# A decoder trunk: token factors of the first norm applied behind the key and value projection instead of ahead of it

**Trace summary.** The page is one execution under the profiler, slowest core; times in us unless marked ns, Lnnn a source line. Parts: engine busy times, 40 slices in busy tenths (PEclk is TensorE's granted clock), DMA queues, the critical chain, the costliest instruction groups (busy, mean ns, idle before and its releaser), DMA issues.

```text
span 531.7 us, 10153 instructions; the slowest of 8 cores (512.9 to 531.7 us)
## 1 busy us (share of the span) xinstructions
PE 500.9 (94%) x4280; PEld 476.9 (90%) x4280; DVE 280.6 (53%) x503; ACT 170.7 (32%) x289; POOL 146.3 (28%) x171
## 2 busy tenths in 40 slices
PE   0799999999998999999989999999999999999996
PEld 0589999999997999999977888899999989999984
DVE  3873696585435153345564334289643323337893
ACT  4453544353433523232223223111123020005470
POOL 3533131212289686999460000000000000000000
PEclk9999999999998999999996568699999999999999
DMA  8906344544544346543572000160079996898860
GB/s 246 332 8 163 102 133 120 159 118 117 121 112 108 120 125 195 166 147 95 181 147 79 1 2 2 46 233 1 2 247 340 340 316 261 287 294 269 304 233 20
DMA packets 32186, 83.63 MB, mean 157 GB/s; under 512 B 12091, under 2 KB 12091, under 8 KB 32141
## 3 DMA queue, kind: packets, MB, share of 16 engines
q1 hardware_dynamic: 25904, 79.96, 47.8%
q10 hardware_dynamic: 5693, 1.15, 1.2%
q0 software_dynamic: 544, 1.87, 1.1%
HBM read 81.62 MB, written 1.36 MB: 156 GB/s over the span
## 4 chain that ended last, share of the span: by engine, by line
PE 84%; DVE 8%; ACT 3%; DMA 2%; issue 1%; ACTq 1%; SPq 0%; DVEq 0%
PE ps L638 23%; PE ps L1062 13%; PE ps L694 10%; PE ps L999 7%; PE ps L828 3%; PE ps L926 2%; DMA x_in<-in_x_t 2%; PE ps L953 2%; PE ps L1085 2%; PE ps L809 2%; PE ps L1087 2%; PE ps L881 2%; PE ps L966 2%; PE ps L937 2%; PE ps L872 2%; DVE h L1453 1%
## 5 line engine op out<-in xcount | busy, mean ns | idle before, releaser
L638 PE MATMUL ps<-h_hi,w_hi 128*128 128x268 f32 (+1 forms) x384 | 83.1, 298 | 0.5 <-DVE conv_out L1559 0.3
L587 POOL TENSOR_TENSOR w_lo<-ring,w_hi 128x1024 fp32r<-128x1024 f32 x24 | 57.9, 2415 | 84.9 <-ACT w_hi L1110 84.3
L638 PE MATMUL ps<-h_lo,w_hi 128*128 128x268 f32 (+1 forms) x384 | 79.1, 288 | 0.0
L638 PE MATMUL ps<-h_hi,w_lo 128*128 128x268 f32 (+1 forms) x384 | 79.0, 287 | 0.0
L694 PE MATMUL ps<-h_own,ring 128*128 128x66 f32 (+1 forms) x576 | 68.2, 272 | 0.0
L694 PEld LDWEIGHTS ps<-h_own,ring 128*128 128x128 f32 x576 | 67.4, 192 | 0.0
L638 PEld LDWEIGHTS ps<-h_hi,w_hi 128*128 128x128 f32 x384 | 60.6, 191 | 1.0 <-issue 0.4
L638 PEld LDWEIGHTS ps<-h_lo,w_hi 128*128 128x128 f32 x384 | 60.6, 191 | 0.0
L638 PEld LDWEIGHTS ps<-h_hi,w_lo 128*128 128x128 f32 x384 | 60.5, 190 | 0.0
L1559 DVE SCALAR_TENSOR_TENSOR conv_out<-ps,prm,conv_out 128x528 f32<-128x528 f32 x48 | 36.8, 767 | 35.2 <-ACT conv_out L1172 34.1
L1062 PE MATMUL ps<-h_n,late 128*128 128x96 f32 x256 | 28.9, 275 | 0.0
(11 more groups left out here) (304 smaller groups left out, 956.7 us busy)
## 6 DMA issues: line engine op xcount, KB each, us to landing
ring<-in_w_units SPq DMA_DIRECT2D x86, 512.0 KB, 5.7
late<-in_w_units SPq DMA_DIRECT2D x8, 2048.0 KB, 10.3
m_mem<-in_w_units SPq DMA_DIRECT2D x4, 2048.0 KB, 10.5
v_mem<-in_w_units SPq DMA_DIRECT2D x4, 1536.0 KB, 8.6
x_in<-in_x_t SPq DMA_DIRECT2D x4, 528.0 KB, 7.9
x_t_blocks<-tri_solved SPq DMA_DIRECT2D x6, 96.0 KB, 3.4
sel_raw<-in_selects POOLq DMA_DIRECT2D x1, 512.0 KB, 10.5
small_raw<-in_w_small SPq DMA_DIRECT2D x1, 384.0 KB, 11.8
```

Source lines behind the costliest of these rows:

```text
L587: nc.gpsimd.tensor_tensor(w_lo[:, u % 2, :], ring[:, slot, :], w_hi[:, u % 2, :].bitcast(F32), ALU.subtract).then_inc(sem("w_lo"), 1)
L638: mm = nc.tensor.matmul(out[:, half, :], a(s, k), x[:, k, HALO - halo + half * HL:HALO + (half + 1) * HL], start=start and n == 0, stop=st ...
```

**Starting point.**

| what | us |
|---|---|
| median of 3 runs (lowest, highest) | 530.84 (527.85, 531.56) |
| profiled execution, which is also its slowest core's span | 531.7 |
| spans of the 8 cores in it | 512.9 to 531.7 |
| busy in the span: TensorE, VectorE, ScalarE, GpSimd | 500.9, 280.6, 170.7, 146.3 |
| the three kinds of product at L638 | 83.1, 79.1, 79.0 |
| TensorE busy, 0 to 13.3 us, 13.3 to 20, 20 to 25 | 0.00, 5.26, 3.03 |
| VectorE busy, 50 to 100 us, 100 to 150, 150 to 200, 200 to 250 | 35.69, 28.43, 18.53, 23.25 |
| DMA, 10 to 13.3 us, 13.3 to 20, 20 to 25 | 312, 334, 341 GB/s |

**Reference program.**

```python
def rmsnorm(x, g):
    xf = x.astype(jnp.float32)
    y = xf * lax.rsqrt(jnp.mean(xf * xf, axis=-1, keepdims=True) + EPS)
    return (y * g.astype(jnp.float32)).astype(x.dtype)
...
    h_res = jnp.concatenate([meta, x], axis=1)
...
        h = rmsnorm(h_res, norm1_g[l])
        proj = h @ w_in[l]
        (fq, fk, fv, f_logit, gq, gk, gv, b_logit, a_logit, gz, gate_logit) = jnp.split(proj, IN_SPLIT, axis=-1)

        fq = rmsnorm(fq.reshape(B_, L, FOX_HEADS, FOX_HEAD_DIM), fox_q_norm_g[l])
        fk = rmsnorm(fk.reshape(B_, L, FOX_HEADS, FOX_HEAD_DIM), fox_k_norm_g[l])
...
        y_a = fox_attention(fq, fk, fv, log_f).reshape(B_, L, FOX_W) @ w_branch_a[l]

        qkv = jax.nn.silu(causal_dwconv(jnp.concatenate([gq, gk, gv], axis=-1), gdn_conv_w[l]))
...
        o_b = gated_delta_rule(gq, gk, gv, beta, g)
        o_b = rmsnorm(o_b, gdn_norm_g[l]).astype(x.dtype) * jax.nn.silu(gz.reshape(B_, L, GDN_HEADS, GDN_HEAD_DIM))
        y_b = o_b.reshape(B_, L, GDN_W) @ w_branch_b[l]

        gates = jax.nn.sigmoid(gate_logit).reshape(B_, L, N_BRANCH, D)
        mixed = gates[:, :, 0] * y_a + gates[:, :, 1] * y_b
        h_res = h_res + mixed @ w_out[l]

        h = rmsnorm(h_res, norm2_g[l])
        up = causal_dwconv(h @ w_up[l], ffn_conv_w[l])
        u_gate, u_val = jnp.split(up, 2, axis=-1)
        h_res = h_res + (jax.nn.silu(u_gate) * u_val) @ w_down[l]
    return h_res[:, N_META:]
```

**Change tried.** The input is no longer multiplied by the token factors ahead of the projection: `h_hi` and `h_lo` are split from x times the channel gains. The sums over channels come after the logits, and the inverse root (`root1`) is multiplied in by VectorE when a kv unit leaves PSUM (`take`), for the logits in `stat_in`, and for the own tokens in `own_input`. The convolution reads that SBUF copy, `unit_out`, whose halo is zero, so a unit's products have 264 columns in each half, where the convolved ones had 268. The bank is free after `take`. Unit 0 is loaded behind the first quarter of x; parameters and small weights go by ScalarE's queue. The 16 warm-up matmuls are left out. Own steps begin with kv unit 2 and not 1. Tanh writes straight to `k_c` or `v_c`, where VectorE then finishes in place.

```diff
-    steps = [("split", 0), ("split", 1), ("first", 0), ("stat_in", 0)]
+    steps = [("split", 0), ("split", 1), ("first", 0)]
...
             if q == 0:
+                if u == 1:
+                    steps.append(("split", u + 1))
                 if u:
                     steps.append(("take", u - 1))
-                if 1 <= u and u + 1 < len(KV):
+                if u == 1:
+                    steps.append(("stat_in", 0))
+                if 2 <= u and u + 1 < len(KV):
                     steps.append(("split", u + 1))
-            if 1 <= u < len(KV) and (q == 1 or (q == 3 and u % 2)) and len(own) > OWN_LEFT:
+            if 2 <= u < len(KV) and (q == 1 or (q == 3 and u % 2)) and len(own) > OWN_LEFT:
                 own_step()
...
             for i in range(X_PARTS):
                 at = slice(i * KD // X_PARTS, (i + 1) * KD // X_PARTS)
                 sp.dma_start(x_in[:, at, :], x_t[:, at, :]).then_inc(sem(f"x_loaded{i}"), 16)
-            sp.dma_start(small_raw[:], w_small).then_inc(sem("small_loaded"), 16)
-
+                if i == 0:
+                    load_unit(0, 0)
...
             for u in range(len(KV)):
                 pool.wait_ge(sem("w_hi"), u + 1)
                 slot = PLACE[("kv", u)][0]
                 nc.gpsimd.tensor_tensor(w_lo[:, u % 2, :], ring[:, slot, :], w_hi[:, u % 2, :].bitcast(F32),
                                         ALU.subtract).then_inc(sem("w_lo"), 1)
-                if u == 1:
-                    for k in range(1, KD, 2):
-                        input_low(pool, nc.gpsimd, k)
+                if u == 0:
+                    pool.wait_ge(sem(f"x_loaded{X_PARTS - 1}"), 16)
+                    pool.dma_start(cst[:], consts).then_inc(sem("const_loaded"), 16)
+                    pool.dma_start(sel_raw[:], selects).then_inc(sem("selects_loaded"), 16)
...
+            def input_sums():
+
+                pe.wait_ge(sem("ones"), 1)
+                pe.wait_ge(sem("n1_added"), KD)
+                for half in range(2):
+                    nc.tensor.matmul(pair(2)[:, half, :], ones[:], root1[:, half * HL:(half + 1) * HL],
+                                     start=True, stop=True).then_inc(sem("n1_sum"), 1)
+
             def first(_):
 
-                pe.wait_ge(sem("ones"), 1)
-                for half in range(2):
-                    pe.wait_ge(sem("n1_added"), 2 * KD - 1 + half)
-                    nc.tensor.matmul(pair(0)[:, half, :], ones[:], root1[:, half * HL:(half + 1) * HL],
-                                     start=True, stop=True).then_inc(sem("n1_sum"), 1)
-
-                pe.wait_ge(sem("w_hi"), 1)
-                for _ in range(WARM):
-                    nc.tensor.matmul(ps[:, 4, :], w_hi[:, 0, 0:P], w_hi[:, 0, 0:512], start=True, stop=True)
-
                 pe.wait_ge(sem("small_lo"), 1)
-                pe.wait_ge(sem("pads"), 1)
-                pe.wait_ge(sem("w_lo"), 1)
-                for k in range(KD):
-                    pe.wait_ge(sem(f"n1_lo{k % 2}"), k // 2 + 1)
-                    logits = split_products(pair(SIDE, R_END), SMALL_PARTS, 0, k, k == 0, k == KD - 1)
-                    if k == KD - 1:
-                        logits.then_inc(SIDE_READY, 1)
-                    mm = split_products(wide_pair(0), UNIT_PARTS, 0, k, k == 0, k == KD - 1, HALO)
+                for step in range(KD + UNIT_BEHIND):
+                    if step < KD:
+                        pe.wait_ge(sem("n1_lo"), step + 1)
+                        logits = split_products(pair(SIDE, R_END), SMALL_PARTS, 0, step, step == 0, step == KD - 1)
+                        if step == KD - 1:
+                            logits.then_inc(SIDE_READY, 1)
+                    k = step - UNIT_BEHIND
+                    if k == 0:
+                        pe.wait_ge(sem("w_lo"), 1)
+                    if k >= 0:
+                        mm = split_products(pair(0), UNIT_PARTS, 0, k, k == 0, k == KD - 1)
+                    if step == KD:
+                        input_sums()
                 mm.then_inc(sem("kv_done"), 1)
...
-                    out, halo = (wide_pair(u % 2), HALO) if u in GDN_OF else (pair(u % 2), 0)
-                    mm = split_products(out, UNIT_PARTS, u % 2, k, k == 0, k == KD - 1, halo)
+                    mm = split_products(pair(u % 2), UNIT_PARTS, u % 2, k, k == 0, k == KD - 1)
...
+                if i == 0:
+                    pe.wait_ge(sem("h_own"), 1)
...
             def first(_):
+                act.dma_start(prm[:], params).then_inc(sem("params_loaded"), 16)
+                act.dma_start(small_raw[:], w_small).then_inc(sem("small_loaded"), 16)
                 act.wait_ge(sem("ones"), 1)
                 nc.scalar.activation(root1[:, 0:1], ones[:, 0:1], ACT.Sqrt)
+                act.wait_ge(sem("params_loaded"), 16)
                 for k in range(KD):
                     if k % (KD // X_PARTS) == 0:
                         act.wait_ge(sem(f"x_loaded{k * X_PARTS // KD}"), 16)
+                    nc.scalar.activation(h_hi[:, k, :], x_in[:, k, :], ACT.Copy, scale=param("norm1", k)
+                                         ).then_inc(sem("n1_hi"), 1)
                     if k >= 2:
-                        act.wait_ge(sem("n1_added"), 2 * (k - 1))
+                        act.wait_ge(sem("n1_added"), k - 1)
                     nc.scalar.activation(sq[:, k % 2, :], x_in[:, k, :], ACT.Square).then_inc(sem("n1_sq"), 1)
-                act.wait_ge(sem("small_loaded"), 16)
-                nc.scalar.copy(small_hi[:], small_raw[:]).then_inc(sem("small_hi"), 1)
-                split(0)
-                act.wait_ge(sem("params_loaded"), 16)
+                    if k == 0:
+                        act.wait_ge(sem("small_loaded"), 16)
+                        nc.scalar.copy(small_hi[:], small_raw[:]).then_inc(sem("small_hi"), 1)
+                    if k == 1:
+                        split(0)
+                split(1)
                 for half in range(2):
                     act.wait_ge(sem("n1_sum"), half + 1)
-                    nc.scalar.activation(root1[:, half * HL:(half + 1) * HL], pair(0)[:, half, :], ACT.Sqrt,
+                    nc.scalar.activation(root1[:, half * HL:(half + 1) * HL], pair(2)[:, half, :], ACT.Sqrt,
                                          bias=param("eps"), scale=1.0 / D).then_inc(sem("n1_rooted"), 1)
-                split(1)
-                for k in range(KD):
-                    act.wait_ge(sem("n1_h"), k + 1)
-                    nc.scalar.copy(h_own[:, k, :], h32[:, k % 2, QI0:])
-                    nc.scalar.copy(h_hi[:, k, HALO:], h32[:, k % 2, :]).then_inc(sem("n1_hi"), 1)
                 act.wait_ge(sem("selects_loaded"), 16)
                 nc.scalar.copy(sel_r[:], sel_raw[:]).then_inc(sem("selects"), 1)
...
             def take(u):
-                what, j = KV[u]
-                act.wait_ge(sem("kv_done"), u + 1)
-                if u in GDN_OF:
-
-                    b = GDN_OF[u]
-                    if b == 0:
-                        act.wait_ge(sem("taps_halved"), 1)
-                    if b >= 2:
-                        act.wait_ge(sem("woven"), b - 1)
-                    nc.scalar.activation(halves(conv_out[:, b % 2, :]), wide_pair(u % 2)[:, :, HALO:], ACT.Copy,
-                                         scale=param("gdn_taps", b * GDN_TAPS + GDN_TAPS - 1)).then_inc(sem("first_tap"), 1)
+                if u not in GDN_OF:
                     return
-                if what == "fk":
-                    dst = fk[:, j, :]
-                else:
-                    dst = fv_in[:, j % 2, :]
-                    if j >= 2:
-                        act.wait_ge(SIDE_READY, SIDE_NO[("turn_v", j - 2)] + 1)
-                nc.scalar.copy(halves(dst), pair(u % 2)).then_inc(sem("taken"), 1)
+                b = GDN_OF[u]
+                wait_taken(act, u)
+                if b == 0:
+                    act.wait_ge(sem("taps_halved"), 1)
+                if b >= 2:
+                    act.wait_ge(sem("woven"), b - 1)
+                nc.scalar.activation(conv_out[:, b % 2, :], unit_out[:, u % 2, HALO:], ACT.Copy,
+                                     scale=param("gdn_taps", b * GDN_TAPS + GDN_TAPS - 1)).then_inc(sem("first_tap"), 1)
 
             def silu(b):
                 act.wait_ge(sem("conv"), (b + 1) * (GDN_TAPS - 1))
-                if b:
-                    act.wait_ge(sem("woven"), b)
-                nc.scalar.activation(tanh_out[:], conv_out[:, b % 2, :], ACT.Tanh).then_inc(sem("tanh"), 1)
+                if b == 0:
+                    act.wait_ge(sem("h_own"), 1)
+                if b >= HEADS + LANE_HEADS.start:
+                    act.wait_ge(sem("tri_stored"), 16)
+                nc.scalar.activation((k_c if b < HEADS else v_c)[:, b % HEADS, :], conv_out[:, b % 2, :], ACT.Tanh
+                                     ).then_inc(sem("tanh"), 1)
...
             def first(_):
 
-                nc.vector.memset(h_hi[:, :, 0:HALO].bitcast(F32), 0.0)
```

(121 more changed lines are left out.)

16 lines of the change are left out of this document (removed).

**Estimate beforehand.** TensorE, busy for 94% of the span, was taken as the bound, so its stream's start and halts count. The sum was 530.8 - 15.5 (start) - 1 (columns) + 1 (waits), about 515.5 us, range 508 to 523.

**After the run.** Slower: a run takes 2.2% more time than it did.

The changed kernel takes 544.03 us (median of 4 runs), the kernel before 531.2 us in the same comparison. The ratio is 1.0224 with an interval of 1.0151 to 1.0297: slower and clear of the noise, where 515.5 us had been forecast. Some executions of these kernels had a die at a lower granted clock and took longer; they count in the medians, and the ratios leave them out. The profiled execution has a span of 544.6 us on its slowest core, 526.9 to 544.6 us over the eight.

What follows compares the result with a forecast made beforehand.

Steps and rivals of the forecast that it cites:

- The four columns fewer in each product: Kv projection on TensorE: four columns fewer of 268 in two thirds of 241 us of products, at most 2.4 us, counted as 1 us.
- The gain at the start: Input stage: root and reciprocal leave the path, so the first unit ends at about 21 to 22 us, gaining 15 to 16 us.
- 2.7 us of transfer: Input loads: unit 0 (512 KB) and small weights (384 KB) come among the last quarter of x, at 334 GB/s.
- The claim that the warm-up products stood in a wait and give nothing: Start on TensorE: leaving out the warm-up products was said to change nothing, as they stood in a wait.
- What was to be hidden behind the second unit: Sums, roots and reciprocals before the first bank is taken: reciprocals near 20 to 24 us, bank needed near 27, just hidden.
- the price of the waits in the projection: VectorE in the projection: new eviction of about 0.77 us per unit and slower taps, 1 us put on such waits.
- VectorE's idle half: VectorE, said to be idle about half the time; set against the added eviction and longer taps.
- Its own row of a v unit: The v rows on VectorE, read as showing that taps from SBUF take at worst 1.12 rather than 0.77 us.
- The strongest way to the other side: Projection: TensorE waits for all added VectorE work, 16 units of 1.85 us, 30 us, about 545 us; slower by over 1% 0.03.

**Why the prediction was wrong.**

**The main cause.** Convolution taps on VectorE that read two operands in SBUF are held up while GpSimd subtracts for `w_lo`, and they lie in the loop that feeds TensorE. With the taps put back to PSUM alone, everything else as changed, the kernel took 528.43 us and not 544.03 us (its taps leave out the token factors and the shift between tokens). With GpSimd's subtraction cut to an eighth of its columns and the taps left in SBUF, the mean of a tap fell from 1141 to 814 ns and the time to 528.05 us. A tap that meets no subtraction takes 0.77 us from either memory; one that began at 59.40 us, within a subtraction from 58.77 to 61.56 us, took 2.74 us and ended 0.58 us behind it. The page "SBUF — State Buffer" of the Trainium skill says, in "Who interferes with whom", that a VectorE instruction with two SBUF inputs contends with a GpSimd instruction that reads SBUF, and that one with at most one SBUF input, outside the 2-port modes, does not. Under "Summary: rules for kernel authors" the same page of the Trainium skill says that the second one to issue is blocked until the first has finished. These traces agree with both, with 2777 ns for the longest tap from SBUF and 770 ns for the longest from PSUM.

**How it reaches TensorE.** Taps end, tanh begins on ScalarE, the next unit's weight cast stands behind it and behind a first tap that waits for the eviction, GpSimd's subtraction stands behind the cast, and the products behind that. The subtraction then meets the next taps. In the longest gap the eviction itself came 10.6 us after its unit's last product, as it stands on VectorE behind work for the gates, which ScalarE had begun late, behind the tanh of stretched taps. TensorE waited 13.4 us for `w_lo` in seven places, three of them over 3 us, where it had waited 0.2 us. From 30 to 265 us it was busy 216.80 us rather than 230.87 us, and behind the gaps it ran for some us at half its clock (granted 0.50 from 61.6 to 65.5 us). In the 60 to 90 us stretch the granted clock was 0.85, where it had been 1.00. The difference in busy time is 14.1 us, and by the granted clocks, as an estimate, some 5 us more are lost (they were 0.98, 0.85 and 0.93 in pieces of 30, 30 and 25 us and 1.00 else, which is 30 x 0.17 + 25 x 0.07 = 6.9 us; before, 0.94 in one piece of 30 us, 1.8 us); less the 7 us gained at the start this makes 12 us, and the last product came 9.2 us later. The four columns fewer in each product, at most 2.4 us, are part of the difference. The span grew by 12.9 us.

**The gain at the start was half right.** That root, reciprocals and normalization leave the path of the first product was right. It was to bring the end of the first unit from 37.4 to 21 or 22 us and brought it to 30.4 us: 7 us and not 15.5. The forecast priced the first unit's weights and the small weights together as 2.7 us of transfer ahead of the last part of x. It left out ScalarE's order: the first cast of x waited for the parameters until 8.11 us, the next cast for the small weights until 11.22 us, and the casts of the other blocks of x stood behind them. The first product began at 13.10 us. Up to 21.3 us pairs of products took 0.44 us rather than 0.24 us, and 1.25 us went on a wait for a low part of x that took VectorE 2.41 us beside GpSimd's first subtraction, where its neighbours took 0.75 us. It also left out TensorE's own work: the 48 pairs of the logits and the first unit make 11.7 us even at 0.24 us, so an end at 21 to 22 us needed a start near 10 us (an estimate from these rows). The claim that the warm-up products stood in a wait and give nothing left this out: before, they ran ahead of the first products, and these then took 0.24 us a pair. No run put them back, so their share stays open. What was to be hidden behind the second unit, the sums, roots and reciprocals, ended at 33.2 us and not near 24 us, and still TensorE did not wait for a bank.

**The step that failed outright** is the price of the waits in the projection. The prediction had the longer taps (1.12 us at worst) and the new eviction (0.77 us; measured 0.70 us), and set them against VectorE's idle half: "I put 1 us on such waits." In place of that 1 us some 19 us were lost. The idle half was read from 170 to 250 us alone; from 50 to 100 us VectorE had been busy for 35.69 of 50 us before the change, and there two of the three long waits came (4.94 us up to 61.62 us, 3.20 us up to 85.71 us). Still, VectorE was only 64% busy from 30 to 265 us afterwards (150.38 us). Its work has a place in a loop over three engines, and a mean share says nothing of that. Its own row of a v unit at 1124 ns beside taps at 768 ns, which differ in whether both operands lie in SBUF, was taken for a size and not for a sign of who else was running: the five instructions of that row took from 0.71 to 1.97 us. Elsewhere the kernel before had the sign as plainly, in an addition of the gates that takes 0.70 us in the changed kernel, with GpSimd's subtraction beside it:

```profile
60.22 2.76 DVE L1480 TENSOR_TENSOR m_mem<-m_mem 96x522 f32<-96x522 f32 x1
```

```profile
59.93 2.50 POOL L587 TENSOR_TENSOR w_lo<-ring,w_hi 128x1024 fp32r<-128x1024 f32 x1 [10.59 <-ACT w_hi L1110]
```

The strongest way to the other side, with the stretched taps and evictions all on TensorE's path, had been told, at about 545 us; that came near by luck, by terms that were both too large, 30 us of waits and 15.5 us of gain where some 19 and 7 us were measured, and a chance of 0.03 for slower was far too low. The forecast's sum as written, 530.8 - 15.5 - 1 + 1, is 515.3 us and not 515.5, which changes nothing.

**Two rival causes fell.** That the order alone is to blame, with the cast behind the new eviction: with the cast moved ahead, the kernel took 548.15 us. The subtraction still met taps (1009 ns in the mean) and now other SBUF work of VectorE too (a copy of 0.42 us took 2.48 us), and the granted clock was 0.85 to 0.89 from 60 to 150 us. That the evictions are to blame: with ScalarE emptying the banks by plain copies, it took 542.9 us, and 539.5 us in its fastest run. With the taps in PSUM the time went from 528.43 to 523.03 us by the same move, and the last kv product came 2.5 to 2.7 us earlier; whether the time really fell, the spread of the runs leaves open.

**What stays open.** With the subtraction cut short the last kv product came at 256.8 to 262.0 us, 6 us or more ahead of the kernel before (264.6 to 268.2 us), yet the time of 528.05 us equals the 528.53 us beside it. The slowest core of that profile needed 265 us from there to its end, another 248 us, at granted clocks of 0.50 and 0.93 from 290 to 310 us, in the attention; why a core gets one or the other was not tried.

**What to carry to other kernels.**

Before moving an operand of a VectorE instruction from PSUM to SBUF, look at what GpSimd does in the same microseconds: an instruction that reads two tensors from SBUF, as these taps do, can cost most of GpSimd's remaining time on top of its own, and the least, median and longest duration of its line show what the mean blurs. When several engines pass work round a loop, price an added instruction by the loop that it sits in, not by its engine's idle share; and where a wait names the last link (here the weight split), shorten the link that is stretched before reordering the queue.

**What the runs showed of the hardware that was not expected.**

The contention also strikes copies of 96 x 6 elements: one of them, beside the subtraction, took 2.31 us, in the kernel with the eviction on ScalarE, where the same copy takes 0.16 us in the changed kernel. VectorE and GpSimd with the eviction on ScalarE, in order of time:

```profile
56.10 2.31 DVE L1480 COPY m_mem<-m_mem 96x6 f32<-96x6 f32 x1
...
59.06 0.17 DVE L1480 COPY m_mem<-m_mem 96x12 f32<-96x12 f32 x1
```

```profile
55.87 2.52 POOL L577 TENSOR_TENSOR w_lo<-ring,w_hi 128x1024 fp32r<-128x1024 f32 x1 [9.00 <-ACT w_hi L1104]
```

At the start the records of the granted clock show 1.00 from 13.1 to 21.2 us, although pairs of products follow each other at 0.44 us there, as they do later where the granted clock is 0.50. "TensorE: Matmul & The Clock Gate" in the Trainium skill, under "What's actually happening", says of the engine that "the default state is throttled, and activity releases the throttle"; the spacing agrees with that and the record of the first microseconds does not.
